# One layer of attention and gated convolution: the first-stage weight feed cut k by k, high halves first, with a ninth raw buffer

## The chip, the cores and the metric

The kernel runs on the 8 cores of one Trainium2 chip. Each core computes 256 of the 2048 positions on its own and reads the 128 positions before them as a halo; the cores exchange nothing. The metric is the device time of the slowest core, in microseconds.

## The reference

```
xn   = rms_norm(x, norm_g)                      # x: 2048 x 1024, float32
proj = xn @ w_in                                # 1024 -> 3328 columns
q, k, v, g_attn, b_gate, c_gate, h_in, g_conv = split(proj)
q, k = partial_rope(q), partial_rope(k)         # first 16 of 64 dims
attn = sliding_window_sink_attention(q, k, v, sinks)   # window 128, 8 heads, 2 kv heads
y_attn = attn * silu(g_attn)
y_conv = b_gate * conv3(c_gate * h_in, conv_w) * silu(g_conv)
out  = rms_norm(x + concat(y_attn, y_conv) @ w_out, final_g)
```

Every product of the projections is made in three passes of reduced-precision operands: each float32 operand is split into a high half (rounded to the matmul's format) and a low half (what is left), and high by high, high by low and low by high are summed in PSUM.

## The kernel before

The weights are 34 items of 128 x 1024 (512 KB each): K, V, four of Q, twenty for the gates and the convolution, eight of the output projection (ITEMS, line 56). An item is loaded into one of RAW = 8 raw buffers (w_raw), split by ACT into its high half (`split_w`, lines 511 to 516) and by DVE into its low half (lines 729 to 732), both in w_split, which has SPLIT = 6 places, and used by PE. The input x is held transposed: eight blocks k of 128 features, each 384 positions wide. The loops over k below run over these eight blocks.

The order of the work is written out by hand. Each engine runs a list of slots s = 0 to 33, one for each item, and tables at the top of the file (lines 91 to 134) say in which slot an engine does which other piece: squares, sums, rope, the attention's steps. Waits are on semaphores that count.

**The first stage.** Items 0 to 5 (K, V, Q) aren't loaded whole. PIECES (lines 69, 70) cuts them into eleven pieces (k0, k1, j0, j1): the k blocks k0 to k1 of the items j0 to j1, alternately K and V (j 0 to 2) and Q (j 2 to 6). The first four pieces have one k, later ones two; the last two are Q's k 6 and k 7. SP issues the transfers in this order, before each K/V piece that of x's same k blocks (lines 396 to 403); x of k 0 and the input gain g_in are issued by ACT (lines 650, 651). `split_piece` then handles a piece as a whole: ACT makes x_hi for the k of a K/V piece (line 524) and the high half of the piece (line 527); DVE makes x_lo (line 739) and the low half (line 744). A two-k Q piece is one instruction of 1024 columns on each. PE (`first_products`, lines 1051 to 1067) waits for the piece's low half, then runs all its matmuls: for every k and every tile of 128 positions the three passes (PASSES, line 1049). There are 9 matmuls of 256 columns for K/V and 6 of 512 for Q for each k. Before them PE runs 12 matmuls on zeros as a warm-up (line 1214).

**Sums of squares.** ACT squares the first half of x after piece 6 and the second after piece 8 (SQUARES_AFTER; line 532). DVE adds each half onto itself in slots 2 and 3 (`add_squares`, line 752), then the two (`add_halves`, lines 757, 759), after its last piece. PE sums them at slot 6 (line 1094), DVE adds epsilon (`mean_square`, line 763), GpSimd takes the power (line 448), and r goes to K, V and Q.

**Behind the stage.** After `first_products` PE turns the rope table (line 1111), then runs `product` for items 6 on (line 1085), each waiting for its low half. DVE makes the low half of item s + 3 in slot s, ACT the high half of item s + 4 in slot s. DVE copies the turned rope table (`copy_ropes`, line 768) in slot 6. SP loads item j into raw buffer j mod RAW when the low half of item j - RAW is made (`load_w`, line 393). The semaphore w_lo counts low halves of items; DVE's last piece raises it by 6 at once (line 746), so item 8 waits for the end of the whole feed. SP is in order: what stands behind a waiting load waits too.

## Time and profile before

| | us |
|---|---|
| median of 3 runs (lowest, highest) | 132.14 (131.8, 132.63) |
| the profiled execution | 131.82 |
| its span, slowest core (core 0) | 130.3 |
| its span, quickest core | 128.4 |
| PE busy, core 0 | 119.1 (91% of the span) |
| DVE, ACT, GpSimd busy, core 0 | 92.9, 85.7, 29.0 |

The span runs from a core's first to its last instruction; the execution's time has 1.5 us more around it. PE is TensorE's matmuls and PEld its weight loads, DVE is VectorE, ACT ScalarE, POOL GpSimd, SP SyncE; a q behind a name is that engine's queue of instructions or DMA issues. In rows of a timeline the first number is the start in us from the span's start, the second the length; x2 means two instructions merged; the square bracket holds the engine's idle time before it and what ended it. Matmuls overlap: the length of a merged row holds the last one's drain as well.

### The profile page before, as it was taken

How to read it: one execution, taken by the hardware profiler on the slowest of the kernel's cores; microseconds unless marked ns; L12 is line 12 of the kernel's file. 1: busy time of each engine (PE TensorE's matmuls, PEld its weight loads, DVE VectorE, ACT ScalarE, POOL GpSimd, SP SyncE). 2: the span in 40 equal slices, each digit the busy share in tenths (PEclk: the TensorE clock that was granted, in tenths of full speed). 3: DMA queues.
4: the chain of work that ended last, by engine and by line, in shares of the span. 5: the costliest groups of instructions: out<-in, count | busy, mean ns of one | idle time of the engine just before them, and what ended most of it. 6: DMA issues, size and time to landing. Idle time of an engine off the chain costs nothing.

```text
span 130.3 us, 2677 instructions; the slowest of 8 cores (128.4 to 130.3 us)
## 1 busy us (share of the span) xinstructions
PE 119.1 (91%) x822; PEld 111.5 (86%) x822; DVE 92.9 (71%) x168; ACT 85.7 (66%) x180; POOL 29.0 (22%) x39
## 2 busy tenths in 40 slices
PE   4849999999999999999999999999999999999900
PEld 4648989898999999899999999999989888888900
DVE  1072576797498799998988895899659989903660
ACT  3173499627698959459896897489998674202460
POOL 3000000000502004000255069905682000000530
PEclk9999999999999999999999999999999999999995
DMA  1979999559999978633456337305896000000044
GB/s 28 200 176 231 357 320 307 175 164 253 323 312 332 264 292 213 239 89 125 148 174 220 109 151 185 142 0 200 255 282 239 0 3 3 0 5 0 0 161 161
DMA packets 11055, 22.27 MB, mean 171 GB/s; under 512 B 1424, under 2 KB 6288, under 8 KB 11040
## 3 DMA queue, kind: packets, MB, share of 16 engines
q1 hardware_dynamic: 10608, 21.76, 54.3%
q10 hardware_dynamic: 432, 0.33, 0.9%
q8 instruction: 7, 0.11, 0.4%
q14 instruction: 8, 0.07, 0.2%
HBM read 21.04 MB, written 1.05 MB: 170 GB/s over the span
## 4 chain that ended last, share of the span: by engine, by line
PE 81%; DMA 9%; SPq 2%; issue 2%; DVE 2%; ACT 1%; POOLq 0%; DVEq 0%; ACTq 0%
PE ps_proj L1085 44%; DMA w_raw<-in_w_items 9%; PE ps_s L1190 9%; PE ps_s L1063 7%; PE ps_t L1190 4%; PE ps_s L1152 3%; PE ps_o L1182 3%; PE ps_r L1190 2%; PE ps_o L1190 2%; SPq L400 2%; PE ps_t L1167 1%; PE ps_proj L1063 1%; PE ps_o L1063 1%; PE ps_t L1063 1%; DVE w_split L744 1%
## 5 line engine op out<-in xcount | busy, mean ns | idle before, releaser
L1085 PE MATMUL ps_proj<-x_hi,w_split 128*128 128x256 f32 (+1 forms) x320 | 61.0, 285 | 0.0
L1085 PEld LDWEIGHTS ps_proj<-x_hi,w_split 128*128 128x128 f32 x320 | 50.8, 190 | 0.1
L1085 PE MATMUL ps_proj<-x_lo,w_split 128*128 128x256 f32 (+1 forms) x160 | 45.2, 282 | 0.0
L731 DVE TENSOR_TENSOR w_split<-w_raw,w_split 128x1024 fp32r<-128x1024 f32 x28 | 34.5, 1237 | 0.7 <-ACT w_split L516 0.5
L516 ACT ACTIVATE w_split<-w_raw 128x1024 fp32r<-128x1024 f32 x28 | 29.1, 1054 | 4.9 <-PE ps_proj L1063 3.7
L1085 PEld LDWEIGHTS ps_proj<-x_lo,w_split 128*128 128x128 f32 x160 | 30.4, 190 | 0.2
L456 POOL TENSOR_TENSOR x<-x,r_all 128x256 f32<-128x256 f32 x4 | 5.5, 1380 | 30.2 <-DVE x L861 30.2
L744 DVE TENSOR_TENSOR w_split<-w_raw,w_split 128x512 fp32r<-128x512 f32 (+2 forms) x11 | 7.9, 736 | 5.7 <-ACT w_split L527 5.7
L1063 PE MATMUL ps_s<-w_split,x_hi 128*128 128x512 f32 x32 | 10.9, 424 | 0.3 <-DVE w_split L744 0.3
L527 ACT ACTIVATE w_split<-w_raw 128x512 fp32r<-128x512 f32 (+2 forms) x11 | 7.1, 659 | 3.6 <-DMA w_raw<-in_w_items 3.5
L739 DVE SCALAR_TENSOR_TENSOR x_lo<-x,g_in,x_hi 128x384 fp32r<-128x384 f32 x8 | 4.7, 615 | 6.5 <-ACT x_hi L524 6.5
L1190 PE MATMUL ps_s<-w_split,mix_hi 128*128 128x512 f32 x32 | 9.2, 394 | 0.0
L597 ACT ACTIVATE probs<-probs,neg_max 128x128 f32<-128x128 f32 x16 | 6.2, 391 | 3.7 <-DVE neg_max L912 3.7
L448 POOL TENSOR_TENSOR r<-mean_eps,minus_half 128x3 f32<-128x3 f32 x1 | 1.7, 1742 | 30.7 <-DVE mean_eps L763 30.7
L1063 PEld LDWEIGHTS ps_s<-w_split,x_hi 128*128 128x128 f32 x32 | 6.2, 206 | 1.5 <-issue 0.5
L524 ACT ACTIVATE x_hi<-x,g_in 128x384 fp32r<-128x384 f32 x8 | 4.6, 607 | 3.9 <-DMA g_in<-in_g_in_t 2.9
L703 ACT ACTIVATE q_st<-q_rows 128x512 fp32r<-128x512 f32 x2 | 1.3, 633 | 8.6 <-DVE q_rows L1004 8.6
L1063 PE MATMUL ps_s<-w_split,x_lo 128*128 128x512 f32 x16 | 6.7, 419 | 0.0
L1190 PEld LDWEIGHTS ps_s<-w_split,mix_hi 128*128 128x128 f32 x32 | 5.6, 188 | 0.9
L1063 PEld LDWEIGHTS ps_t<-w_split,x_hi 128*128 128x128 f32 x16 | 3.2, 222 | 3.4 <-issue 3.0
L1063 PE MATMUL ps_t<-w_split,x_hi 128*128 128x256 f32 x16 | 3.8, 323 | 2.5 <-DVE w_split L744 2.5
L495 POOL TENSOR_TENSOR x<-q_rows,x 128x512 f32<-128x512 f32 x1 | 1.3, 1305 | 20.6 <-DVE q_rows L1004 20.6
(147 smaller groups left out, 229.3 us busy)
## 6 DMA issues: line engine op xcount, KB each, us to landing
w_raw<-in_w_items SPq DMA_DIRECT2D x30, 512.0 KB, 6.7
w_raw<-in_w_items SPq DMA_DIRECT2D x7, 256.0 KB, 9.8
x<-in_x_t SPq DMA_DIRECT2D x3, 384.0 KB, 10.5
x<-in_g_final SPq DMA_DIRECT2D x1, 512.0 KB, 5.2
q_rows<-in_x_own SPq DMA_DIRECT2D x1, 512.0 KB, 5.4
probs<-in_x_own SPq DMA_DIRECT2D x1, 512.0 KB, 4.8
out<-q_rows SPq DMA_DIRECT2D x2, 256.0 KB, 2.4
w_raw<-in_w_items SPq DMA_DIRECT2D x2, 128.0 KB, 5.3
```

The source lines that it names most:

```text
L456: pool.tensor_tensor(tile, tile, r_all[:, HALO:], ALU.mult).then_inc(y_scaled, 1)
L516: act.activation(w_split[:, j % SPLIT, 0], w_raw[:, j % RAW], ACT.Copy).then_inc(w_hi, 1)
L524: act.activation(x_hi[:, k], x[:, k], ACT.Copy, scale=g_in[:, k:k + 1])\
L527: act.activation(w_split[:, j0:j1, 0, rows], w_raw[:, j0:j1, rows], ACT.Copy)\
L597: act.activation(probs[:, un % 2, i], probs[:, un % 2, i], ACT.Exp, bias=neg_max[:, un, i:i + 1], scale=SCALE, accum_out=row_sum[:, un, i: ...
L731: dve.tensor_tensor(w_split[:, j % SPLIT, 1], w_raw[:, j % RAW], w_split[:, j % SPLIT, 0].bitcast(F32), ALU.subtract).then_inc(w_lo, 1)
L739: dve.scalar_tensor_tensor(x_lo[:, k], x[:, k], g_in[:, k:k + 1], x_hi[:, k].bitcast(F32), ALU.mult, ALU.subtract)\
L744: dve.tensor_tensor(w_split[:, j0:j1, 1, rows], w_raw[:, j0:j1, rows], w_split[:, j0:j1, 0, rows].bitcast(F32), ALU.subtract)\
L1063: mm = pe.matmul(dst, (x_hi, x_lo)[v][:, k, b * P:(b + 1) * P], w_split[:, j0:j1, w, k * P:(k + 1) * P], start=k == 0 and n == 0, stop=k = ...
L1085: mm = pe.matmul(bank(j), w_split[:, j % SPLIT, w, k * P:(k + 1) * P], (x_hi, x_lo)[v][:, k, W - n:], start=k == 0 and i == 0, stop=k == K ...
L1152: mm = pe.matmul(ps_s[:, i // 2, (i % 2) * 2 * P:(i % 2 + 1) * 2 * P], q_st[:, g * GROUP + i, b * P:(b + 1) * P], k_st[:, 2 * g + part, b ...
L1190: return pe.matmul(ps_out[i], (mix_hi, mix_lo)[v][:, ITEMS[j][1], b * P:(b + 1) * P], w_split[:, j % SPLIT, w, c0:c1], start=first, stop=last)
```

## The change

PE, ACT and DVE now take the first stage in SPLITS: each piece cut into its single k blocks, sixteen in all (K/V of k 0, Q of k 0, the same of k 1; then K/V of k 2, K/V of k 3, Q of k 2, Q of k 3, and so on; at the end K/V of k 6, of k 7, Q of k 6, of k 7). The transfers keep the eleven pieces, but x of k 0 is now SP's first, g_in ACT's first, and the second piece (Q of k 0, BY_SCALAR) is issued by ACT behind g_in. PE runs a block pass by pass over the tiles: high by high as soon as the high halves are there, then x's low by w's high, then x's high by w's low (FIRST_PASSES). w_lo is raised by 2 with the last half of K and V and by 4 with Q's, so the buffers of items 0 and 1 are free at the former. RAW is 9. DVE's folds stand in the feed, behind splits 11 and 13 (FOLDS_AFTER), and the addition of the two halves in slot 1; ACT's squares stand behind splits 9 and 13, which are the same places in its order as before; the rope copy moves from slot 6 to 5, ahead of the mean.

```diff
--- before.py
+++ after.py
@@ -68,6 +68,9 @@
 
 PIECES = [(0, 1, 0, 2), (0, 1, 2, 6), (1, 2, 0, 2), (1, 2, 2, 6), (2, 4, 0, 2), (2, 4, 2, 6), (4, 6, 0, 2),
           (4, 6, 2, 6), (6, 8, 0, 2), (6, 7, 2, 6), (7, 8, 2, 6)]
+BY_SCALAR = 1
+
+SPLITS = [(i, k, j0, j1) for i, (k0, k1, j0, j1) in enumerate(PIECES) for k in range(k0, k1)]
 assert [kind for kind, _ in ITEMS[:FIRST]] == ["K", "V"] + ["Q"] * PAIRS
 LAST = 3
 assert all(kind == "O" for kind, _ in ITEMS[N - LAST:])
@@ -81,16 +84,17 @@
 VECTOR_PARTS = [0, 2]
 SCALAR_PARTS = [1, 3, 4]
 
-RAW = 8
+RAW = 9
 SPLIT = 6
 BANKS = 3
 HI_AHEAD = 4
 LO_AHEAD = 3
 
 
-SQUARES_AFTER = {6: 0, 8: 1}
-SQUARE_SLOT = [2, 3]
-ROPE_TABLE_SLOT = 6
+SQUARES_AFTER = {9: 0, 13: 1}
+HALVES_SLOT = 1
+FOLDS_AFTER = {11: 0, 13: 1}
+ROPE_TABLE_SLOT = 5
 SUM_SLOT = 6
 SUM_AT = 0
 MEAN_SLOT = 5
@@ -395,10 +399,11 @@
 
             for i, (k0, k1, j0, j1) in enumerate(PIECES):
                 rows = slice(k0 * P, k1 * P)
-                if j0 == 0 and i:
+                if j0 == 0:
                     sp.dma_start(x[:, k0:k1], x_t[:, k0:k1]).then_inc(x_piece_in[i], 16)
-                sp.dma_start(w_raw[:, j0:j1, rows], w_items[j0:j1, :, rows].rearrange("j p c -> p j c"))\
-                    .then_inc(w_piece_in[i], 16)
+                if i != BY_SCALAR:
+                    sp.dma_start(w_raw[:, j0:j1, rows], w_items[j0:j1, :, rows].rearrange("j p c -> p j c"))\
+                        .then_inc(w_piece_in[i], 16)
                 if i == ROPE_AFTER:
                     sp.dma_start(rope_raw, rope[0:ROT_DIM]).then_inc(rope_in, 16)
             for j in range(FIRST, RAW):
@@ -515,12 +520,11 @@
                     act.wait_ge(proj_done, j - SPLIT + 1)
                 act.activation(w_split[:, j % SPLIT, 0], w_raw[:, j % RAW], ACT.Copy).then_inc(w_hi, 1)
 
-            def split_piece(i):
-                k0, k1, j0, j1 = PIECES[i]
-                rows = slice(k0 * P, k1 * P)
+            def split_piece(s):
+                i, k, j0, j1 = SPLITS[s]
+                rows = slice(k * P, (k + 1) * P)
                 if j0 == 0:
                     act.wait_ge(x_piece_in[i], 16)
-                for k in range(k0, k1) if j0 == 0 else ():
                     act.activation(x_hi[:, k], x[:, k], ACT.Copy, scale=g_in[:, k:k + 1])\
                         .then_inc(x_hi_done, 1)
                 act.wait_ge(w_piece_in[i], 16)
@@ -647,12 +651,14 @@
                 act.wait_ge(made, MADE.index(ITEMS[j]) + 1)
                 act.activation(mix_hi[:, tile], y[:, tile], ACT.Copy).then_inc(mix_hi_done, 1)
 
-            act.dma_start(x[:, 0:1], x_t[:, 0:1]).then_inc(x_piece_in[0], 16)
             act.dma_start(g_in[:, :], g_in_t).then_inc(g_in_in, 16)
+            k0, k1, j0, j1 = PIECES[BY_SCALAR]
+            act.dma_start(w_raw[:, j0:j1, k0 * P:k1 * P], w_items[j0:j1, :, k0 * P:k1 * P]
+                          .rearrange("j p c -> p j c")).then_inc(w_piece_in[BY_SCALAR], 16)
             act.wait_ge(zeroed, 1)
             act.activation(ones[:, :], zeros[:, :], ACT.Exp)
             act.wait_ge(g_in_in, 16)
-            for i in range(len(PIECES)):
+            for i in range(len(SPLITS)):
                 split_piece(i)
                 if i in SQUARES_AFTER:
                     square_half(SQUARES_AFTER[i])
@@ -731,19 +737,19 @@
                 dve.tensor_tensor(w_split[:, j % SPLIT, 1], w_raw[:, j % RAW],
                                   w_split[:, j % SPLIT, 0].bitcast(F32), ALU.subtract).then_inc(w_lo, 1)
 
-            def split_piece(i):
-                k0, k1, j0, j1 = PIECES[i]
-                rows = slice(k0 * P, k1 * P)
-                for k in range(k0, k1) if j0 == 0 else ():
+            def split_piece(s):
+                i, k, j0, j1 = SPLITS[s]
+                rows = slice(k * P, (k + 1) * P)
+                if j0 == 0:
                     dve.wait_ge(x_hi_done, k + 1)
                     dve.scalar_tensor_tensor(x_lo[:, k], x[:, k], g_in[:, k:k + 1],
                                              x_hi[:, k].bitcast(F32), ALU.mult, ALU.subtract)\
                         .then_inc(x_lo_done, 1)
-                dve.wait_ge(w_hi_piece, i + 1)
-                last = i == len(PIECES) - 1
+                dve.wait_ge(w_hi_piece, s + 1)
+                last = k == KT - 1
                 dve.tensor_tensor(w_split[:, j0:j1, 1, rows], w_raw[:, j0:j1, rows],
                                   w_split[:, j0:j1, 0, rows].bitcast(F32), ALU.subtract)\
-                    .then_inc(w_lo if last else w_lo_piece, FIRST if last else 1)
+                    .then_inc(w_lo if last else w_lo_piece, j1 - j0 if last else 1)
 
             def add_squares(i):
 
@@ -933,14 +939,13 @@
 
             dve.memset(k_st[:, 0].bitcast(F32), 0.0).then_inc(zeroed, 1)
             dve.wait_ge(g_in_in, 16)
-            for i in range(len(PIECES)):
+            for i in range(len(SPLITS)):
                 split_piece(i)
+                if i in FOLDS_AFTER:
+                    add_squares(FOLDS_AFTER[i])
 
             for s in range(N):
-                for i in range(2):
-                    if s == SQUARE_SLOT[i]:
-                        add_squares(i)
-                if s == SQUARE_SLOT[1]:
+                if s == HALVES_SLOT:
                     add_halves()
                 if s == ROPE_TABLE_SLOT:
                     copy_ropes()
@@ -1047,23 +1052,26 @@
         @block.tensor
         def _(pe):
             PASSES = ((0, 0), (0, 1), (1, 0))
+            FIRST_PASSES = ((0, 0), (1, 0), (0, 1))
 
             def first_products():
 
-                for i, (k0, k1, j0, j1) in enumerate(PIECES):
-                    if i < len(PIECES) - 1:
-                        pe.wait_ge(w_lo_piece, i + 1)
-                    else:
-                        pe.wait_ge(w_lo, FIRST)
-                    for k in range(k0, k1):
-                        pe.wait_ge(x_lo_done, k + 1)
+                for s, (_, k, j0, j1) in enumerate(SPLITS):
+                    pe.wait_ge(x_hi_done, k + 1)
+                    pe.wait_ge(w_hi_piece, s + 1)
+                    for n, (v, w) in enumerate(FIRST_PASSES):
+                        if v == 1:
+                            pe.wait_ge(x_lo_done, k + 1)
+                        if w == 1 and k < KT - 1:
+                            pe.wait_ge(w_lo_piece, sum(at < KT - 1 for _, at, _, _ in SPLITS[:s + 1]))
+                        if w == 1 and k == KT - 1:
+                            pe.wait_ge(w_lo, j1)
                         for b in range(TILES) if j0 == 0 else range(1, TILES):
                             dst = kv_out[b] if j0 == 0 else q_out[b - 1]
-                            for n, (v, w) in enumerate(PASSES):
-                                mm = pe.matmul(dst, (x_hi, x_lo)[v][:, k, b * P:(b + 1) * P],
-                                               w_split[:, j0:j1, w, k * P:(k + 1) * P],
-                                               start=k == 0 and n == 0, stop=k == KT - 1 and n == 2)
-                    if k1 == KT:
+                            mm = pe.matmul(dst, (x_hi, x_lo)[v][:, k, b * P:(b + 1) * P],
+                                           w_split[:, j0:j1, w, k * P:(k + 1) * P],
+                                           start=k == 0 and n == 0, stop=k == KT - 1 and n == 2)
+                    if k == KT - 1:
                         mm.then_inc(proj_done, j1 - j0)
 
             def product(j, inside):
```

## Rows read from the trace of the kernel before

**Rows 1.** The page: its head, and the chain that ended last by engine.

```profile
span 130.3 us, 2677 instructions; the slowest of 8 cores (128.4 to 130.3 us)
...
PE 81%; DMA 9%; SPq 2%; issue 2%; DVE 2%; ACT 1%; POOLq 0%; DVEq 0%; ACTq 0%
```

**Rows 2.** The chain in order of time: start us, length us, what.

```profile
4.60 11.10 DMA w_raw<-in_w_items
...
15.79 1.07 ACT w_split L527
...
16.95 1.24 DVE w_split L744
...
18.46 2.99 PE ps_s L1063 x12
...
23.60 2.75 PE ps_s L1063 x12
...
31.25 0.47 PE ps_proj L1111 x6
```

**Rows 3.** PE's waits over the span: for whom, us in total, times, longest us.

```profile
PE ps_s L1063 <- DVE w_split L744: 0.3, 1, 0.3
```

**Rows 4.** PE in order of time, core 0: start us, length us.

```profile
8.45 0.77 PE L1063 MATMUL ps_t<-w_split,x_hi 128*128 128x256 f32 x2 [2.49 <-DVE w_split L744]
...
11.79 1.05 PE L1063 MATMUL ps_s<-w_split,x_hi 128*128 128x512 f32 x2
...
14.47 0.63 PE L1063 MATMUL ps_s<-w_split,x_hi 128*128 128x512 f32 x2
```

**Rows 5.** ACT in order of time, core 0.

```profile
1.54 0.48 ACTq L651 DMA_DIRECT2D g_in<-in_g_in_t  x1
...
6.51 0.61 ACT L524 ACTIVATE x_hi<-x,g_in 128x384 fp32r<-128x384 f32 x1 [2.90 <-DMA g_in<-in_g_in_t]
...
9.09 0.42 ACT L527 ACTIVATE w_split<-w_raw 128x256 fp32r<-128x256 f32 x1 [0.45 <-DMA w_raw<-in_w_items]
...
22.42 1.47 ACT L532 ACTIVATE gate_th<-x 128x1536 f32<-128x1536 f32 x1
23.79 1.14 ACT L527 ACTIVATE w_split<-w_raw 128x512 fp32r<-128x512 f32 x2
...
31.48 1.06 ACT L516 ACTIVATE w_split<-w_raw 128x1024 fp32r<-128x1024 f32 x1 [0.86 <-DMA w_raw<-in_w_items]
```

**Rows 6.** Transfers, core 0: two issued at 1.07, two at 1.54; KB, us to landing.

```profile
w_raw<-in_w_items SPq DMA_DIRECT2D x1, 128.0 KB, 4.2
x<-in_x_t ACTq DMA_DIRECT2D x1, 192.0 KB, 4.0
...
g_in<-in_g_in_t ACTq DMA_DIRECT2D x1, 4.0 KB, 4.8
w_raw<-in_w_items SPq DMA_DIRECT2D x1, 256.0 KB, 5.2
```

**Rows 7.** ACT in order of time, core 2: the Q piece of k 2, 3.

```profile
12.78 1.06 ACT L527 ACTIVATE w_split<-w_raw 128x1024 fp32r<-128x1024 f32 x1 [0.50 <-DMA w_raw<-in_w_items]
```

**Rows 8.** PE in order of time, core 3: its first product.

```profile
8.35 0.47 PE L1063 MATMUL ps_t<-w_split,x_hi 128*128 128x256 f32 x2 [2.39 <-DVE w_split L744]
```

**Rows 9.** DVE in order of time, core 0.

```profile
24.51 1.29 DVE L744 TENSOR_TENSOR w_split<-w_raw,w_split 128x512 fp32r<-128x512 f32 x2 [0.74 <-ACT w_split L527]
25.72 0.95 DVE L752 TENSOR_TENSOR attn_o<-attn_o 128x768 f32<-128x768 f32 x1
...
28.71 0.56 DVE L759 TENSOR_TENSOR probs<-gate_th 128x384 f32<-128x384 f32 x1
29.77 2.59 DVE L731 TENSOR_TENSOR w_split<-w_raw,w_split 128x1024 fp32r<-128x1024 f32 x2 [0.50 <-ACT w_split L516]
...
33.83 0.25 DVE L768 COPY rope_rows<-ps_proj 128x96 f32<-128x96 f32 x1
```

**Rows 10.** The chain in order of time: a product with the values.

```profile
78.00 0.94 PE ps_o L1182 x4
```

More of the change, by code:

```diff
@@ L124 @@
     assert list(slots) == sorted(slots)
-assert K_OUT_SLOT <= V_HIGH_SLOT and SQUARE_SLOT[0] <= SQUARE_SLOT[1] and Q_ROPE_SLOT[0] >= K_ROPE_SLOT
+assert K_OUT_SLOT <= V_HIGH_SLOT and Q_ROPE_SLOT[0] >= K_ROPE_SLOT
 assert all("C" not in (a[0], b[0]) or a[0] != b[0] for a, b in zip(ITEMS, ITEMS[1:]))
```

## The prediction

> **What bounds the kernel now.** I read the page's chain of waits first: PE carries 81% of it and DMA another 9% [rows 1]. The chain in order of time says where that transfer lies: at the very start, until 15.7 us, then one ACT instruction, one DVE instruction, and from 18.46 on nothing but PE [rows 2]. PE's waits agree: besides the starts of the warm-up and of the first product the longest is 0.3 us [rows 3]. So from 18.46 to the end the kernel is PE at its own pace, and only what lets PE have its first-stage operands earlier can shorten it. The first stage ends at 31.25 on core 0, the slowest core; what follows takes 130.3 - 31.25 = 99.05 us [rows 1, 2].
>
> How much PE work the first stage is: twelve Q matmuls (two k) take 2.75 [rows 2]. From 18.46 to 31.25 lie three such groups (the first, after an idle stretch, 2.99) and two K/V groups of two k, so a K/V group is (12.79 - 2.99 - 2 x 2.75) / 2 = 2.15. Eight k cost 4 x (2.75 + 2.15) = 19.6 us at the full clock. PE began at 8.45, so 22.8 were used: 3.2 too many. Some 2.5 of these are the clock: two 512-column matmuls took 1.05 us at 11.79 and 0.63 at 14.47, that is 1.2 GHz first and 2.4 GHz after about 13.7 [rows 4]. The rest is the idle time ahead of 18.46, where K/V and Q of k 2, 3 were split.
>
> **The change, part by part.**
>
> *Start of PE.* Now the first matmul waits for: g_in (landed 1.54 + 4.8 = 6.34), x_hi of k 0 at 6.51 (0.61 long), the high K/V half, then x_lo and the low K/V half on DVE; it runs at 8.45 [rows 4, 5, 6]. In the new program g_in goes first on ACT's queue, x on SP's queue, and Q of k 0 (256 KB) behind g_in on ACT's. The transfer issued first on each queue landed 4.0 and 4.2 us after its issue at 1.07 [rows 6]; I take 5.1 for x and no later for g_in. K/V of k 0 is now second on SP, beside the Q transfer. Its bounds are 5.3 (where it lands now) and 6.7 (1.5 + 5.2, where the third piece lands now, after the same 576 KB in all) [rows 6]; I take 6.1, in the middle. Then 0.1 to wake, 0.42 for the 256-column half, and 0.27, which is what lies between DVE's end (18.19) and PE's start (18.46) [rows 2, 5]: PE starts at 6.9, bounds 6.1 to 7.5, instead of 8.45. x_lo (0.61) is made beside the K/V half, and the low K/V half is ready at 7.1, while PE needs it after six matmuls. High-by-high first thus takes DVE out of the start of every piece.
>
> *The feed's own limit.* An earlier start alone does not bring the whole 1.5. Before Q of k 2, 3, PE has 19.6 - (12.79 - 0.24) = 7.05 us of work, which from 6.9 would be over at 14.0 at the full clock. But Q of k 2, 3 lands at 15.7 [rows 2]. Nothing in the change makes it land earlier: the same 2.3 MB stand ahead of it, in the same order. So this piece sets core 0's end. Now: ACT 1.07, DVE 1.24, PE at 18.46 [rows 2]. New: ACT splits k 2 alone, 512 wide: one of the pair at 23.79 takes 0.6 (1.14 for two) [rows 5]. 15.79 + 0.62 + 0.27 = 16.68. PE can start there 1.78 us earlier (low bound 0, if PE has not finished k 2, 3 of K/V; high bound 2.5, if the transfer lands earlier as on other cores: core 2 has it at 12.78 [rows 7]). Should the clock stay low for 5.25 us again (as from 8.45 to 13.7), PE has done 2.6 of the earlier 7.05 at 12.15 and the rest at 16.6: just in time.
>
> *After that, is the feed ahead?* From 16.68 PE needs: Q of k 2, 3 to 19.4, K/V 4, 5 to 21.6, Q 4, 5 to 24.3, K/V 6, 7 to 26.5, Q 6, 7 to 29.3. ACT's order and work hardly change: more, smaller instructions, and two 256-wide ones cost some 0.1 more than one of 512. Its second square half now ends at 23.9 and the last Q halves at 24.9 [rows 5]; new some 0.3 later, 25.2, against 26.5 when PE wants the first of them. It is ahead of PE by over a microsecond, so the end of the stage is 16.68 + 12.79 = 29.47. **Sum: 31.25 - 29.47 = 1.78 us off.**
>
> *The other cores.* They vary in when the Q piece lands. Core 2's is at 12.78, so it is bound by PE: 6.9 + 19.6 + what the low clock costs. That cost is up to 2.5 as now, giving 29.0. Core 3 starts its real products at the full clock at 8.35 (two 256-column matmuls in 0.47, against 0.77 on core 0) [rows 4, 8]. Its landing lies between. All give 27 to 29.5, so core 0's sort of core stays the slowest, and its number stands for the maximum.
>
> *Folds inside the feed.* DVE now does fold, fold, halves from 25.72 to 29.27, and the low half of item 6 from 29.77 to 31.0; PE's first later product needs it at 31.25 + 0.47 (turning the rope table) = 31.72, so 0.7 of cover [rows 2, 9]. New: the second fold waits for the second square (24.2) and is done at 25.15; the low Q halves at 26.4 (1.29 for both) against 27.6, when PE wants the first; the two added halves at 28.0 (1.5 in all); item 6's low half at 29.2. PE wants it at 29.47 + 0.47 = 29.94. The cover stays 0.7. The fold moved ahead of the last Q halves is hidden by the same lead; without cover it costs its 0.95. Moving the rope copy ahead of the mean costs DVE 0.25 there [rows 9], at most 0.3 in the chain to r, which I cost at nothing (bounds 0 and 0.3).
>
> *Passes, waits, buffers.* The same 120 matmuls, each with a weight load as now. More waits stand between matmuls; where four matmuls have a wait ahead of each (the products with the values) they take 0.94, 0.235 each, as uninterrupted ones of 512 columns do (2.75 / 12 = 0.23) [rows 2, 10]. So a met wait costs nothing; an unmet one costs 0.27 and more. The ninth raw buffer lets SP issue item 8 behind item 7 instead of after 25.8; now ACT waits 0.86 for it at 31.48 and PE does not [rows 5]. Items 9 and 10 are issued when the last K/V low half is done, about 24, and 11 on at 26.4 instead of 25.9. Behind those waits on SP stand only weight loads, none wanted before 32. Worth nothing by itself, bounds -0.3 and +0.3.
>
> *Two queues.* In the rows x (ACT's queue) and K/V (SP's) start together and land 4.0 and 4.2 us after issue, and 320 KB were then through [rows 6]: the two queues share one rate. The Trainium skill ("DMA: Bandwidth & Descriptors", Issuing engines are not separate DMA queues) says the same in general: transfers begun by several engines run on the same 16 DMA engines and interleave, and only issue time is saved. By that rule alone K/V of k 0 would land with Q at the late end and PE would start at 7.5; core 0's end would stay where the landing at 15.7 puts it.
>
> **The time.** 130.3 - 1.8 = 128.5 of span; the profiled execution took 131.82, 1.5 more than its span, so 130.0. The median of the runs shown is 132.14, 0.24% above it: 130.0 x 1.0024 = 130.3 us.
>
> **Rivals.**
> 1. *More than that.* The slow landing on core 0 is this execution's luck, or two queues at the start fill the lull. Then the PE-bound number holds: 6.9 + 19.6 + 1.0 = 27.5 to 28.3, gain 3 to 3.7, time near 128.8. For: core 2 shows the piece at 12.78 [rows 7]. Against: the time is that of the slowest of eight cores, and one is always late.
> 2. *The gain is eaten behind the stage.* DVE is late with item 6's low half, or r comes late: cover 0.7, and a second square that ends 1.5 us later than I say uses it up and takes 0.8. Gain 0.3 to 1.2, time 131 to 131.8. For: fold, halves and low half are one unbroken DVE chain. Against: ACT's order is unchanged.
> 3. *The clock eats it (the slower side).* PE starts earlier but is fed in bits; it idles near 14 to 16.7. The clock was granted low after an idle stretch of 2.5 us [rows 4]. If the clock stays low until 20, the work done by then is half of 13.1 = 6.55 and 13.05 remain: end at 33.05, 1.8 later than now, time 133.9. It makes the kernel slower from where the low clock lasts beyond 16.4, since 26.5 + (16.4 - 6.9) / 2 = 31.25. Against: at the low clock PE's work of 7.05 takes twice as long, so it would not idle but work without a break from 6.9, as it did from 8.45 before the clock rose at 13.7. The Trainium skill ("TensorE: Matmul & The Clock Gate", HAM oscillation — how this bites in real kernels) warns of just this, bursts of matmuls with waits for DMA between them that send the clock back to its lower level each time; core 0 kept the full clock over its gap before 18.46, so this trace has short gaps without a fall.
> 4. *It does not do what it says.* If K/V of k 0 lands at 6.7 or later and the landing at 15.7 moves back by a microsecond, as Q's 256 KB on ACT's queue go ahead of x and K/V of k 1, high-first gives 0.8 and no more: 131.3.
>
> **How the numbers follow.** Forecast 0.55, rival 1 0.12, rival 2 0.12, rival 3 0.08, rival 4 0.13. About 1% (1.3 us) is what a measurement can tell from no change. Faster by over 1%: the forecast's 0.55 less 0.06 for its own low side, rival 1, and some 0.09 of rivals 2 and 4: 0.70. Slower by over 1%: most of rival 3 and mishaps like it, 0.07. Between: 0.23. The range goes from 128.8 (rival 1) to 131.7 (most of rivals 2 and 4), leaving out the slower side.
>
> **What would show it.** In the new profile: first product near 6.9; ACT waiting for w_raw until about 15.7 and PE starting Q of k 2 some 0.9 behind it, with a PE idle stretch just before; the rope turn at 29.5 instead of 31.25; no new wait of PE on DVE after it; 99.0 us from there to the end. Wrong would be: the rope turn later than 30.3, a wait of PE for item 6's low half, or 512-column pairs of 1.05 us after 14.

## The result and the profile after

The changed kernel takes 130.71 us (median of 14 runs, 129.75 to 132.19), the kernel before in the same rounds 132.14: ratio 0.9893, 95% interval 0.9868 to 0.9917. A second measurement in a later job gave 0.9885 (0.9843 to 0.9928). So it is faster by 1.1%, 1.4 us. The forecast was 1.8 us.

The rows below are from the second run of the changed kernel; in the execution profiled first, core 4 had a granted clock of 0.50 from 12 to 18 us and ended the stage at 31.7.

The page, its head and the chain that ended last, by engine and by line:

```profile
span 129.8 us, 2736 instructions; the slowest of 8 cores (125.7 to 129.8 us)
...
PE 65%; DMA 16%; SPq 6%; DVE 3%; issue 3%; ACT 3%; POOLq 0%; DVEq 0%; ACTq 0%
```

PE's share of the chain fell from 81% [rows 1] to 65%, DMA's rose from 9% to 16%. The spans now reach down to 125.7, where before they reached to 128.4.

The spans of all cores:

```profile
core 0: 128.6 us, clock 0.988
core 1: 126.0 us, clock 0.994
core 2: 129.8 us, clock 0.985
core 3: 126.9 us, clock 0.984
core 4: 128.0 us, clock 0.988
core 5: 125.7 us, clock 0.992
core 6: 129.6 us, clock 0.986
core 7: 126.4 us, clock 0.983
```

Six cores are between 125.7 and 128.6; the time is that of two others. Every ratio, core mean and slowest core here and below leaves out the executions that took over 1.5% more than the fastest of the same kernel or in which one half of the chip was slowed as a whole; 16 of the changed kernel's 20 remain:

| mean over cores, and slowest core (span, us) | mean | slowest |
|---|---|---|
| kernel before, 17 runs beside the second measurement | 129.71 | 130.47 |
| changed kernel, 16 runs | 127.71 | 129.11 |

The average core gains 2.0 us, the slowest of eight 1.36. (Each mean has a standard error of 0.1 or less, the slowest 0.15.) This table is the better measure for the parts below. From the trace of the kernel before to the one below, the slowest core goes only from 130.3 to 129.8: one execution of each doesn't show the gain.

ACT in order of time on core 2, the slowest; it answers to [rows 5] and [rows 7]:

```profile
4.61 0.61 ACT L528 ACTIVATE x_hi<-x,g_in 128x384 fp32r<-128x384 f32 x1 [1.08 <-DMA g_in<-in_g_in_t]
5.13 0.92 ACT L531 ACTIVATE w_split<-w_raw 128x256 fp32r<-128x256 f32 x2
...
15.35 1.15 ACT L531 ACTIVATE w_split<-w_raw 128x512 fp32r<-128x512 f32 x2 [0.66 <-DMA w_raw<-in_w_items]
...
29.04 1.06 ACT L521 ACTIVATE w_split<-w_raw 128x1024 fp32r<-128x1024 f32 x1 [0.74 <-PE ps_s L1071]
33.50 1.06 ACT L521 ACTIVATE w_split<-w_raw 128x1024 fp32r<-128x1024 f32 x1 [3.41 <-DMA w_raw<-in_w_items]
34.59 0.37 ACT L545 ACTIVATE k_rows<-ps_t,r 128x128 f32<-128x128 f32 x1
```

ACT starts at 4.61 instead of 6.51. The late Q piece (k 2, 3) is taken at 15.35. Then comes what [rows 5] only hint at: ACT waits 3.41 us for item 9's weights, and the copy of K out of PSUM, which r has long allowed, stands behind it.

PE in order of time on the same core (its first product starts at 5.75, right behind the warm-up):

```profile
1.77 4.18 PE L1222 MATMUL ps_t<-k_st 128*128 128x384 f32 x12 [1.77 <-DVE k_st L940]
...
7.21 0.63 PE L1071 MATMUL ps_s<-w_split,x_hi 128*128 128x512 f32 x2
...
28.87 0.54 PE L1119 MATMUL ps_proj<-ident,u 16*128 16x16 f32 x6
29.34 0.83 PE L1102 MATMUL ps_r<-ones,probs 128*128 128x1 f32 x6
...
38.85 0.52 PE L1128 MATMUL ps_t<-ident,k_rows 128*128 128x128 f32 x3 [1.05 <-DVE k_rows L792]
```

A pair of 512-column matmuls takes 0.63 us here at 7.21, the pace of 2.4 GHz; in the kernel before, such pairs took 1.01 to 1.05 us, the pace of 1.2 GHz, on every one of the eight cores somewhere between 9.9 and 13.1 us [rows 4 for core 0]. In this execution of the changed kernel no core has one at the slow pace in the first stage. This first slow stretch is read from the lengths of the matmuls: the granted clock in the profile's windows is 1.00 throughout on core 0 of the kernel before.

And PE's waits behind the stage, same core:

```profile
PE ps_t L1128 <- DVE k_rows L792: 1.0, 1, 1.0
PE ps_proj L1093 <- DVE v_st L826: 0.5, 1, 0.5
```

The stage ends at 28.94 against 31.25 [rows 2], but 1.5 us are waited away between 36 and 39: 0.5 in a product that stands behind V's low halves, 1.0 for K's rotation. The chain in order of time leads back to the origin:

```profile
24.31 0.33 SPq L398
...
24.73 10.02 DMA w_raw<-in_w_items
...
34.85 0.62 ACT k_rows L545 x2
...
38.34 0.27 DVE k_rows L792
```

SP issues two loads, at 24.31 and 24.73, when the buffers of K and V have just been given back. The chain takes the second, since ACT's sequencer meets the wait for item 10 at 34.77, ahead of the copies that the engine still has in its queue. What held the engine is the first, item 9's: by ACT's row its wait ends at 33.5, 9.1 us behind the issue. Core 6 (129.6) has the same: loads issued at 24.51 and 24.94, a stage that ends at 29.3, ACT waiting 2.8 us for item 9, PE 1.1 for K. The six other cores have no PE wait over 0.3 us behind the stage.

### The profile page after: what moved, and what is told of

Its sections match the earlier page's. It is cut to its first block, busy times and chain, and to the rows that moved or that the text cites. A ratio compares the mean times of both kernels' runs of the same rounds, so it can differ in the third digit from the quotient of the medians.

```text
span 130.3 us, 2736 instructions; the slowest of 8 cores (125.7 to 130.3 us)
## 1 busy us (share of the span) xinstructions
PE 119.1 (91%) x822; PEld 111.3 (85%) x822; DVE 93.4 (72%) x173; ACT 86.3 (66%) x185; POOL 29.0 (22%) x39
## 3 DMA queue, kind: packets, MB, share of 16 engines
HBM read 21.04 MB, written 1.05 MB: 169 GB/s over the span
## 4 chain that ended last, share of the span: by engine, by line
PE 84%; DMA 8%; SPq 2%; issue 2%; ACT 1%; DVE 1%; POOLq 0%; ACTq 0%; DVEq 0%
PE ps_proj L1093 44%; PE ps_s L1198 8%; DMA w_raw<-in_w_items 8%; PE ps_s L1071 6%; PE ps_t L1198 4%; PE ps_s L1160 3%; PE ps_o L1190 3%; PE ps_t L1071 2%; PE ps_r L1198 2%; PE ps_o L1198 2%; PE ps_o L1071 2%; PE ps_proj L1071 2%; PE ps_t L1175 1%; SPq L403 1%; SPq L405 1%
## 5 line engine op out<-in xcount | busy, mean ns | idle before, releaser
L750 DVE TENSOR_TENSOR w_split<-w_raw,w_split 128x256 fp32r<-128x256 f32 (+1 forms) x16 | 8.6, 556 | 5.7 <-ACT w_split L531 5.7
L531 ACT ACTIVATE w_split<-w_raw 128x256 fp32r<-128x256 f32 (+1 forms) x16 | 7.9, 514 | 5.1 <-DMA w_raw<-in_w_items 4.9
L1071 PE MATMUL ps_s<-w_split,x_hi 128*128 128x512 f32 x32 | 10.1, 414 | 0.5 <-ACT w_split L531 0.5
L1071 PE MATMUL ps_t<-w_split,x_hi 128*128 128x256 f32 x16 | 5.3, 329 | 2.5 <-ACT w_split L531 2.5
L1198 PE MATMUL ps_t<-w_split,mix_hi 128*128 128x512 f32 x16 | 5.8, 392 | 0.0
```

The costliest lines, as they stand in the source:

```text
L531: act.activation(w_split[:, j0:j1, 0, rows], w_raw[:, j0:j1, rows], ACT.Copy)\
L750: dve.tensor_tensor(w_split[:, j0:j1, 1, rows], w_raw[:, j0:j1, rows], w_split[:, j0:j1, 0, rows].bitcast(F32), ALU.subtract)\
L1071: mm = pe.matmul(dst, (x_hi, x_lo)[v][:, k, b * P:(b + 1) * P], w_split[:, j0:j1, w, k * P:(k + 1) * P], start=k == 0 and n == 0, stop=k = ...
L1198: return pe.matmul(ps_out[i], (mix_hi, mix_lo)[v][:, ITEMS[j][1], b * P:(b + 1) * P], w_split[:, j % SPLIT, w, c0:c1], start=first, stop=last)
```

## The experiments

All ratios are to the kernel before, run in the same job; mean and slowest are differences of core spans from the kernel before in that job (its mean and slowest: 129.71 and 130.47 for the first four, 129.71 and 130.55 for the next four, 130.18 and 131.18 for the last four). The changed kernel itself ran beside the first four only; for the other eight the comparison with it goes by way of the kernel before, which moved by 0.5 us between the jobs. The last column says on how many of its executions a row rests. The code cuts below are shortened: lines that only carry the same edit through (conditions, counts, semaphores) are left out or abbreviated.

| | ratio (95%) | mean core | slowest | executions |
|---|---|---|---|---|
| changed kernel | 0.9885 (0.9843 to 0.9928) | -2.2 | -1.5 | 4 of 6 |
| low halves waited for | 0.9914 (0.9882 to 0.9946) | -1.4 | -1.2 | 6 of 6 |
| pieces whole | 0.9928 (0.9892 to 0.9964) | -1.4 | -1.0 | 8 of 10 |
| old queues | 0.9920 (0.9893 to 0.9948) | -1.4 | -1.1 | 7 of 8 |
| behind the feed as before | 1.0087 (1.0052 to 1.0122) | +0.1 | +1.1 | 6 of 8 |
| fillers on PE | 0.9941 (0.9902 to 0.9980) | -1.4 | -0.9 | 8 of 12 |
| 1 MB less to load | 0.9724 (0.9685 to 0.9763) | -3.5 | -3.8 | 4 of 4 |
| longer rows | 0.9903 (0.9860 to 0.9945) | -1.8 | -1.3 | 5 of 13 |
| eight raw buffers | 0.9901 (0.9873 to 0.9930) | -1.6 | -1.3 | 6 of 6 |
| folds and rope copy late | 0.9987 (0.9945 to 1.0029) | -0.4 | -0.1 | 3 of 12 |
| parts behind the feed alone | 0.9959 (0.9935 to 0.9983) | -0.2 | -0.5 | 8 of 9 |
| warm-up of 8 | 0.9907 (0.9874 to 0.9940) | -1.8 | -1.2 | 8 of 10 |

### The changed kernel again

> The changed kernel itself, as the measure for the runs beside it. Its ratio to the kernel before should be 0.989 again (0.987 to 0.992). Theory A (the stage ends 12.8 us behind the high half of Q of k 2, whose landing the change doesn't move): per core the turn of the rope table is at the start of that high half + 0.9 + 12.6 to 12.8, or earlier-bound by PE's own work, and about 99.0 us follow. Theory B (the clock): on one core or another the clock falls after an idle stretch in the feed, the stage then ends 1 to 3 us later than by A, and that core is often the slowest.

The rule of theory A holds. Core 2: 15.35 + 0.9 + 12.7 = 28.95, measured 28.94. Core 0: Q piece at 15.77, end of the stage 29.62, by the rule 29.4. The cores with an early piece (1, 3, 5, 7) end at 26.9 to 27.3, near PE's own bound: they start at 5.5 to 5.9, so 19.6 us of work alone would end at 25.1 to 25.5, and delays of 0.1 to 0.6 us at a time make up most of the rest. What didn't hold is "about 99.0 us follow": on cores 2 and 6 it is 100.9 and 100.3. The slowest core had a low clock (under 0.978 in the mean) in 3 of the 16 runs only, so theory B is at work now and then, not as a rule.

### Low halves waited for first

```
-  for n, (v, w) in enumerate(FIRST_PASSES):
-      if v == 1: pe.wait_ge(x_lo_done, k + 1)
-      if w == 1: pe.wait_ge(w_lo_piece or w_lo, ...)
+  pe.wait_ge(x_lo_done, k + 1)
+  pe.wait_ge(w_lo_piece or w_lo, ...)
+  for n, (v, w) in enumerate(FIRST_PASSES):
```

> PE waits for both low halves before the first pass of each block; the order of the matmuls stays. Theory A: DVE's low half of Q of k 2 (0.69 us and a wake of 0.1) stands in the path again, so late cores end the stage 0.75 us later, and the time is 0.7 to 0.8 us over that of the changed kernel run beside it: ratio to the kernel before 0.995. Rival (an earlier start of PE is what helps): the first product is 0.7 later, and so is every core's end, the early ones too. Rival (the high-first order does nothing, since low halves are there in time): same as the changed kernel.

The mean core lost 0.8 us against the changed kernel run beside it (0.5 against its 12 earlier runs, 127.78), about what theory A has. In the measured time it was less: 0.991 and not the 0.995 expected, 0.1 to 0.4 us on the slowest core, and the intervals overlap. The first product was later on most cores as well (5.75 to 8.23), and cores 2 and 3 then had a granted clock of 0.50 to 0.68 between 8 and 12 us, so this run does not separate the ways in which high-first helps.

### Pieces taken whole

```
-SPLITS = [(i, k, j0, j1) for i, (k0, k1, j0, j1) in enumerate(PIECES) for k in range(k0, k1)]
+SPLITS = [(i, k0, k1, j0, j1) for i, (k0, k1, j0, j1) in enumerate(PIECES)]
-FOLDS_AFTER = {11: 0, 13: 1}
+FOLDS_AFTER = {7: 0, 8: 1}
```

> ACT and DVE take each piece whole, as before the change (1024 columns for Q of two k), PE still high by high first. Theory A: ACT's 1.07 in place of 0.62 us stands in the path behind the late Q piece: 0.45 us later on late cores, ratio 0.992 to 0.993. Rival (the cut into single k does nothing): same as the changed kernel within 0.1 us.

0.5 to 0.8 on the mean core, as forecast or a little over; in the time, 0.9928, again with overlapping intervals.

### The old queues

```
+act.dma_start(x[:, 0:1], x_t[:, 0:1])
 act.dma_start(g_in[:, :], g_in_t)
-act.dma_start(w_raw[Q of k 0], ...)
```

> x of k 0 and g_in from ACT's queue, Q of k 0 from SP's, as before the change; all else as changed. Theory A: PE's first product goes from about 6.0 to about 7.5, but on late cores the stage ends with the landing of Q of k 2, 3, so the time moves by no more than 0.3 us. Rival (the start counts, as on cores bound by PE): 1.0 to 1.5 us later, ratio about 1.0. Theory B (the clock): PE then has less idle time before Q of k 2, the clock falls on fewer cores, and the time could even be lower than the changed kernel's.

The first product moved to between 6.7 and 8.1. The mean core lost 0.5 to 0.8, more than A's 0.3. The rival's 1.0 to 1.5 is excluded. The slowest core lost 0.3 to 0.5. Theory B came out the other way round: with a later first product the clock is low on more cores, not on fewer. Of 56 cores 19 had a mean granted clock under 0.978 (4 of 128 in the changed kernel, 41 of 136 in the kernel before), and on six of the eight cores in the trace pairs of 512-column matmuls that start between 9.2 and 11.8 us take 1.0 us or more. Part of the loss is the later start and part the slow pace behind it; the run doesn't divide them.

### Behind the feed as before

```
-RAW = 9
+RAW = 8
-    .then_inc(w_lo if last else w_lo_piece, j1 - j0 if last else 1)
+    .then_inc(w_lo or w_lo_piece, FIRST or 1)     # 6, with the last split only
-FOLDS_AFTER = {11: 0, 13: 1}
-ROPE_TABLE_SLOT = 5
+FOLDS_AFTER = {14: 0, 15: 1}
+ROPE_TABLE_SLOT = 6
```

> Everything behind the feed as before the change: eight raw buffers, w_lo raised by 6 at the end, both folds after the last low half, the rope copy in slot 6. Theory A: none of it is in the path (cover 0.7 us before, 0.3 or more now): same as the changed kernel, ratio 0.989, mean core span 127.8. Rival (these parts keep PE fed once the stage ends 2 us earlier): PE waits for the low half of item 6 or for item 8, 0.5 to 1.5 us later, ratio 0.993 to 1.0, with a PE wait on DVE behind the turn of the rope table.

My theory fell here. The stage ended as early as in the changed kernel (26.8 to 30.1 on seven cores; 31.7 on core 4, whose granted clock was low from 17 to 20 us), and the rest was lost behind it; the kernel is slower than the one before. On core 3 PE waits 1.9 us for item 6's low half before it can go on. Theory C of the last four runs came from this. I first put it on the late load of item 8, by ACT's row on core 4:

```profile
29.08 2.01 ACT L521 ACTIVATE w_split<-w_raw 128x1024 fp32r<-128x1024 f32 x2 [2.71 <-PE ps_proj L1071]
33.39 1.06 ACT L521 ACTIVATE w_split<-w_raw 128x1024 fp32r<-128x1024 f32 x1 [2.29 <-DMA w_raw<-in_w_items]
```

The next two undo the parts one at a time.

### Eight raw buffers alone

```
-RAW = 9
+RAW = 8
```

> The changed kernel with eight raw buffers in place of nine, all else as changed: item 8 now waits for the last low half of K, which is made about 24.4. Theory C (what e4_behind lost was the late load of item 8, and PE's waits behind it): the load still lands about 5 us after its issue, at 29.5, ACT wants it at 30, so most cores lose nothing and late ones up to 0.5: mean core 127.9, ratio 0.990. Rival (the ninth buffer itself is what counts): PE waits of 0.5 us and more behind the turn of the rope table, mean core 129 and more.

Ratio 0.990, as theory C had it, but not for nothing: the mean core is 0.3 to 0.6 worse than the changed kernel. PE waits for K's rows on five of eight cores here, 0.3 to 0.9 us, against two cores of the changed kernel; ACT waits 3.3 us for loads on core 0. The load that K's buffer lets go at 24 is now item 8, in place of item 9.

### Folds behind the low halves, rope copy in slot 6

```
-FOLDS_AFTER = {11: 0, 13: 1}
-ROPE_TABLE_SLOT = 5
+FOLDS_AFTER = {14: 0, 15: 1}
+ROPE_TABLE_SLOT = 6
```

> The changed kernel with both folds behind the last low halves and the rope copy back in slot 6; nine raw buffers and the early release stay. Theory C: item 8 is there early, so the rope copy, though behind its low half, comes in time for item 7's product; PE waits 0.3 us at most: mean core 127.9 to 128.1. Rival (DVE's chain of folds, halves and low halves is what e4_behind lost by): PE waits about 1 us for item 6's low half or for the rope copy, mean core 129.

Theory C fell, the rival holds: these two edits carry nearly all of it. The ratio 0.9987 is on the kind side: it is of the three quickest of twelve executions (131.84, 132.69, 133.31 us), and the median of all twelve is 134.73, above the 132.72 of the kernel before. DVE in order of time on core 2, in the execution of 132.69:

```profile
26.63 0.68 DVE L750 TENSOR_TENSOR w_split<-w_raw,w_split 128x512 fp32r<-128x512 f32 x1
27.23 0.95 DVE L758 TENSOR_TENSOR gate_th<-gate_th 128x768 f32<-128x768 f32 x1
28.29 0.96 DVE L763 TENSOR_TENSOR gate_th<-attn_o,gate_th 128x768 f32<-128x768 f32 x1
29.36 0.56 DVE L765 TENSOR_TENSOR probs<-gate_th 128x384 f32<-128x384 f32 x1
29.83 2.35 DVE L737 TENSOR_TENSOR w_split<-w_raw,w_split 128x1024 fp32r<-128x1024 f32 x2
```

and PE there:

```profile
29.80 0.54 PE L1119 MATMUL ps_proj<-ident,u 16*128 16x16 f32 x6
31.30 0.80 PE L1102 MATMUL ps_r<-ones,probs 128*128 128x1 f32 x6 [0.95 <-DVE w_split L737]
```

DVE's chain from the last low Q half to item 6's low half starts when the feed allows it and has no gap: it starts item 6 at 29.83, as the kernel before did at 29.77 [rows 9]. There PE came at 31.72 and never noticed. Here PE comes at 30.3 and waits. Every core has this wait, 0.8 to 1.5 us, and it stands ahead of the sums of squares, so r, K and Q come later too. The rows put it on the folds, which stand ahead of item 6's low half; the rope copy stands behind it, and no run moves one without the other.

The wait is not the whole cost. On four of the eight cores (2, 3, 4 and 5) the clock falls 0.7 to 2.1 us behind its end. Core 2's matmul pairs, and its row of the windows (busy times, then granted clock, DMA share, GB/s):

```profile
32.51 0.63 PE L1093 MATMUL ps_proj<-x_hi,w_split 128*128 128x256 f32 x2
...
35.58 0.40 PE L1093 MATMUL ps_proj<-x_hi,w_split 128*128 128x256 f32 x2
```

```profile
32.00:34.00 2.00, 2.00 (x10) 2.00 (x11) 1.68 (x4) 0.90 (x1) 1.48 (x1) 0.50 0.88 285
```

From the start of the rope table's turn to the end of the span these four cores take 101.6 us in the mean, the four without the fall 100.4, and the eight of the changed kernel 99.6. So the wait costs about 0.8 and the fall another 1.2. The run "behind the feed as before" has the fall on cores 1, 2, 3, 5 and 6, behind waits of 0.7 to 1.9 us; the changed kernel's trace has neither such a wait nor a fall there. Cores 0 and 7 of that run waited 1.1 and 1.7 us and kept the full clock; what decides is not known from these rows.

### The parts behind the feed alone

The kernel before with nine raw buffers, w_lo raised by 2 and 4, the folds behind pieces 7 and 8, the halves in slot 1 and the rope copy in slot 5:

```
-RAW = 8
-ROPE_TABLE_SLOT = 6
+RAW = 9
+ROPE_TABLE_SLOT = 5
+HALVES_SLOT = 1
+FOLDS_AFTER = {7: 0, 8: 1}
```

> The kernel before with only the parts behind the feed: nine raw buffers, w_lo raised by 2 and 4, folds in the feed behind pieces 7 and 8, the halves in slot 1, the rope copy in slot 5. Pieces, passes and queues as before. Theory C (these parts are needed only once the stage ends earlier): PE had no wait there before, so nothing is gained: ratio 0.998 to 1.002, mean core 129.7. Rival (they are worth 2 us in themselves, as their removal from the changed kernel cost): ratio 0.985.

0.996, interval 0.9935 to 0.9983: 0.2 us on the mean core, far from 2. What costs 2.1 us to take away from the changed kernel (all of it, in the run "behind the feed as before") brings 0.2 when it is added to the kernel before.

### One megabyte less to load

```
 for i, (k0, k1, j0, j1) in enumerate(PIECES):
+    j1 = min(j1, 4)
     sp.dma_start(w_raw[:, j0:j1, rows], ...)
+pool.memset(w_raw[:, 4:6], 0.0)
```

> The feed's Q transfers bring two of the four Q items; the other two stay zero, so heads 4 to 7 of the attention are left out of the output's value, while every engine's instructions stay. The feed has 1 MB less of 4.7. Theory A (landings bound the stage's end): Q of k 2, 3 lands some 2 us earlier, PE hardly idles, every core ends the stage at PE's own bound of about 27.0: mean core 126.3, slowest 127.5, ratio about 0.975. Rival (PE or ACT's splits bind, not the transfers): mean core within 0.4 us of the changed kernel's 127.8.

Two of the four Q items stay zero here, so this kernel leaves out half of the attention's heads; the work of PE, ACT and DVE is unchanged. As theory A forecast, within 0.7 us on the slowest core: mean core 126.2, slowest 126.8, ratio 0.972. Every core ends the stage at 26.8 to 27.6, and the spread over cores and runs falls from 1.0 to 0.4 us (standard deviation). So the transfers bind the stage, and their scatter is the scatter of the time.

### Fillers on PE

```
+FILL = {2: 4, 3: 2, 4: 3, 6: 2}
 for s, (_, k, j0, j1) in enumerate(SPLITS):
+    for _ in range(FILL.get(s, 0)):
+        pe.matmul(ps_r[:, 0:W], k_st[:, 0, 0:P], k_st[:, 0], start=True, stop=True)
```

> Eleven matmuls of 384 columns on zeros added on PE, ahead of K/V of k 1 (4), Q of k 1 (2), K/V of k 2 (3) and Q of k 2 (2); 0.16 us each at the full clock, 1.8 in all. They fill the stretches in which PE idles for the feed. Theory B (the clock falling after idle stretches makes the slowest core): no core shows a low clock after its first 4 us of products, the mean core is 0.3 to 1.0 us slower than the changed kernel's 127.8 (cores that were ahead of the feed pay for the matmuls), the slowest of eight 0.3 to 1.0 faster. Theory A alone (late landings make the slowest core): mean core up, slowest of eight as it was, 129.3, or up by 0.3.

No core of 64 had a mean clock under 0.978. With 4 of 128 in the changed kernel that is too few to show that the matmuls keep the clock up. The mean core lost 0.6 to 0.8, and the slowest of eight did not gain but lost 0.4 to 0.7. The clock is a cause in single executions, not what makes the slowest core in most. In this run's trace the slowest core (6, 129.7) again waits 1.06 us for K's rows at 38, as cores 2 and 6 of the changed kernel do.

That it can be one is seen in the run with longer rows, PE in order of time on core 6:

```profile
12.14 1.19 PE L1071 MATMUL ps_s<-w_split,x_hi 128*128 128x512 f32 x2 [2.10 <-ACT w_split L532]
13.14 1.05 PE L1071 MATMUL ps_s<-w_split,x_lo 128*128 128x512 f32 x2
...
15.84 0.28 PE L1071 MATMUL ps_t<-w_split,x_hi 128*128 128x256 f32 x1
```

Two 512-column matmuls in 1.05 us: 1.2 GHz, behind an idle stretch of 2.10, where 2.4 GHz had been granted before; 3.3 us later it is back. That core ended the stage at 29.99, the seven others at 28.0 to 28.9. This is what the Trainium skill ("TensorE: Matmul & The Clock Gate", HAM oscillation — how this bites in real kernels) describes, a wait for DMA between bursts that sends the clock down; this row agrees, at 2.1 us of idle time. But core 0 of the changed kernel idled 1.94 us ahead of 10.4 and 1.59 ahead of 14.7 and kept 1.00. And core 6 was not the slowest of its run: cores 4 and 5 (129.6 and 129.8) ended the stage at 28.0 and 28.4, then waited 0.7 and 0.9 us for item 6's low half and had a granted clock of 0.50 from 32 to 34.

### Longer rows

```
-sp.dma_start(w_raw[:, j0:j1, rows], w_items[j0:j1, :, rows].rearrange("j p c -> p j c"))
+sp.dma_start(first[:, k0:k1, j0:j1], w_first[:, k0:k1, j0:j1])   # [partition, k, j, column]
```

> The first six items are laid out so that the K/V piece of one k is 1 KB in a row and Q's is 2 KB, in DRAM and in the raw buffers, in place of rows of 512 bytes (1 KB for two k); bytes, pieces and order stay. The rate in the first 12 us is 140 to 240 GB/s on late cores against 350 to 390 later. If the short rows set the early rate, pieces land 1 to 2 us earlier, PE's idle time ahead of Q of k 2 goes, mean core about 127.0, slowest 128.3, ratio 0.980. If the memory that all eight cores read at once sets it: same as the changed kernel.

The same as the changed kernel, with 8751 packets in place of 11055. The length of the rows does not set the early rate. That the cores' common memory does is not shown by this, only not excluded.

### A warm-up of 8

```
-WARM_UP = 12
+WARM_UP = 8
```

> The changed kernel with 8 warm-up matmuls in place of 12, which end near 4.5 in place of 5.9. On most cores of the changed kernel the first product stands at 5.75, right behind the warm-up. Theory D (the warm-up holds the first product up): it starts at 4.9 to 5.5 on early cores, mean core 0.2 lower, slowest of eight as it was, since late cores wait for the feed. Theory B (the clock): with less work before, the clock is low for longer at the start, mean core 0.3 to 0.8 higher, the slowest of eight too.

Theory D did not hold. The first product starts at 5.5 to 6.1 on six cores, no earlier than with 12, now with 0.8 to 1.4 us idle ahead of it:

```profile
1.77 2.90 PE L1222 MATMUL ps_t<-k_st 128*128 128x384 f32 x8 [1.77 <-DVE k_st L940]
5.50 0.55 PE L1071 MATMUL ps_t<-w_split,x_hi 128*128 128x256 f32 x1 [0.83 <-ACT w_split L531]
```

That it stood right behind the warm-up was mostly chance: with 8 it waits for the high half. The mean core is 0.2 to 0.4 slower than the changed kernel, within what these runs tell, so theory B's 0.3 to 0.8 is neither shown nor excluded.

## Why the prediction was right, and where it was not

**The bound and its formula: right.** The stage ends 0.9 + 12.7 us behind the start of Q of k 2's high half, or near PE's own bound; 28.94 and 29.62 on two late cores against my 29.47, and a megabyte less brings every core to 27. High-first and single k are worth 0.5 to 0.8 us each on the mean core, near the terms 0.7 and 0.45; on the slowest core the two runs show 0.1 to 0.6, within their noise. (Of the 2.3 MB that I put ahead of Q of k 2, 3, its own 512 KB are a part; 1.8 stand ahead. Nothing hangs on it.)

**The start of PE: too late in the working.** I took 6.9, with bounds 6.1 and 7.5; it was 5.5 to 5.9 on most cores. K/V of k 0 landed 2.7 to 3.8 us after its issue, at 4.2 to 5.3, ahead of my lower bound 5.3 on nearly all cores. I had ordered the bounds by bytes in flight, from rows that had landed in another order. As the sum did not hang on this term, it cost nothing; on cores bound by PE it brought about one more microsecond, which the maximum doesn't show. For these cores I had also kept up to 2.5 us for the low clock, and had them end at 29.0. With the first product right behind the warm-up, no core in this trace is at the slow pace after 7.6 us, where before each was at it until some time between 11.3 and 14.7; they end at 26.9 to 27.3. The Trainium skill's rule on queues ("DMA: Bandwidth & Descriptors", Issuing engines are not separate DMA queues) put K/V at the late end; here it landed ahead of Q all the same (2.7 to 3.8 against 3.8 to 5.5 us), so sharing the engines did not mean landing together.

**The folds: the arithmetic right, the standing of the edit missed.** I worked out that DVE would be done with item 6 at 29.2 and PE come at 29.94, and the changed kernel has no wait there. But I called the cover the same 0.7 and did not say what it was bought with: without the moved folds PE waits 0.8 to 1.5 us on every core, half the cores in the trace then lose 1.2 us more to a low clock, and the whole change is worth nothing (0.9987 at best).

**The term that was mis-sized: "99.05 us follow", and with it the raw buffers "worth nothing".** I wrote that behind SP's waits "stand only weight loads, none wanted before 32". Item 9 is wanted by ACT at about 30, and behind its high half on ACT stand the copies of K, V and Q. On the slowest cores 100.3 and 100.9 us follow, 1.3 to 1.8 more than I took. This is rival 2 in a place that I did not name: not DVE, but a weight load 9 us long in front of ACT's next copies. The rows show it on the two slowest cores; no run moved that load or those copies.

**The maximum over cores.** I let one late core stand for the slowest of eight. The mean core gained 2.0 us, the slowest 1.4: before, PE's own work levelled the cores (standard deviation 0.7 us over cores and runs), now the landings show through (1.0). The forecast of 1.8 came within 0.4 us partly by luck: on core 2 the stage ended 2.3 us before the old slowest core's, not 1.8, and 1.8 us of that were lost again behind it. Core 0 went as forecast (29.62, then 99.0 us), but was not the slowest. The rest of the miss of 0.4 us lies in the maximum; how it splits between the stage's landings, item 9's, and the clock's few falls in all executions stays open, as only one execution of the kernel before and two of the changed kernel have a trace.

**Rivals 1 and 4** (time near 128.8; 131.3 by a late feed) did not come, though half the cores do end the stage at about 27, where rival 1 had all of them; rival 3, the clock, came on single cores only.

## What to carry to other kernels

When a stage is made to end earlier, every engine that worked in its shadow must move by as much: list who is due at the new end, with the time at which each is done by its own inputs, not by a cover counted from the old end. An edit that brings nothing alone can carry the whole gain of another. A short wait put in front of PE can cost more than its length, when the clock falls behind it. And a maximum over cores of a stage bound by transfers has to be forecast from all cores' landings, not from the one that is slowest in one trace.

No version here that computes the whole output beats the changed kernel beyond the noise. Taking the copies of K, V and Q ahead of item 9's high half on ACT, which the last rows suggest, was not tried.

## What was not expected of the hardware

Item 9's load took 9.1 us on core 2 and 8.7 us on core 6, and it did not wait for others to pass: between 26 and 28 us the DMA engines were mostly idle there. The rows of the changed kernel by windows, cores 2 and 1 (busy time of PE, PEld, DVE, ACT and POOL, granted clock, DMA share, GB/s):

```profile
26.00:28.00 2.00, 2.00 (x11) 1.67 (x10) 1.90 (x4) 1.71 (x2) 0.00 (x0) 1.00 0.30 92
...
26.00:28.00 2.00, 2.00 (x16) 1.50 (x14) 2.00 (x3) 1.26 (x2) 0.00 (x0) 1.00 1.03 377
```

The share is 0.30 on core 2, 0.36 on core 6 and 0.46 on core 0, whose two loads were issued at 24.3 to 24.7; core 1 had issued at 22.43 and reads 1.03. But core 4 issued at 24.29 and reads 0.91, so a late issue alone isn't the cause. What kept a load issued at 24.3 from filling idle engines until 29 isn't known.

In the fourteen traces of this case, 19 cores waited 0.67 us or more for item 6's low half, shortly behind the first stage. On 12 of them the granted clock then fell to 0.50 within 3 us of the wait's end, for some 3 us; on the other 93 cores it never fell between 28 and 40 us. The seven that waited as long and kept the clock aren't told apart by the length of their waits (0.8 to 1.7 us).

And in the first 12 us the cores get 150 GB/s (4 to 6 us) rising to 290 (12 to 14), means over the eight cores, with the DMA engines 74% busy at first; with longer rows the windows up to 10 us read 174, 199 and 219 against 151, 186 and 250. What holds the early rate down isn't known from these runs.
